# Order of the first loads, splits and copies, a transposed stick-breaking product, and a last norm with a quarter row

## What was changed

It does seven things. (1) The small vectors are issued after the load of the fifth unit instead of the fourth. (2) VectorE forms the low part of that unit ahead of the rotation of the queries, and the value chunk accumulates in banks 6 and 7 (the p transposes move to banks 0 and 1), so that TensorE works on values before it transposes each tile of queries. (3) ScalarE copies keys and values ahead of its last split of that stage, in the order first key tile, values, second key tile; VectorE takes the maxima of the first pair ahead of its last split. (4) The stick-breaking product has the values as its stationary operand, and its two heads come out in the two halves of the partitions, already transposed; ScalarE and VectorE split it block by block, and its eight transposes go. (5) The last unit's last half row is done in two quarters, the first of them ahead of the other pieces and the second into a bank of its own. (6) The sum of squares of the second tile has three parts, and GpSimd folds the last one in with one instruction. (7) The stores of the last rows are issued from other queues and with other cuts. Semaphores and numbering follow; those lines are left out below.

```diff
@@ -484,7 +486,7 @@
                         if u == RAW:
                             load_trig()
-                        if u == RAW + 1:
+                        if u == RAW + 2:
                             load_vectors()
@@ -535,9 +537,12 @@
                 load(u0 + 31, rows(w_mlp_out_2[0], 30, 2, 0, D), 2)
 
-                for t in range(T):
-                    sp.wait_ge(out_dve, t + 1)
-                    sp.dma_start(out[0, t * P:(t + 1) * P, 0:HALF], xn[:, t, 0:HALF]).then_inc(stored, 16)
+                sp.wait_ge(out_act, 1)
+                sp.dma_start(out[0, 0:P, HALF:D], xn[:, 0, HALF:D]).then_inc(stored, 16)
+                sp.wait_ge(out_dve, 1)
+                sp.dma_start(out[0, 0:P, 0:HALF], xn[:, 0, 0:HALF]).then_inc(stored, 16)
+                sp.wait_ge(out_dve, 2)
+                sp.dma_start(out[0, P:2 * P, 0:HALF + HALF // 4], xn[:, 1, 0:HALF + HALF // 4]).then_inc(stored, 16)
                 sp.wait_ge(stored, 16 * 2 * T)
@@ -628,10 +633,13 @@
                 norm_rstd(7)
                 for t in range(T):
-                    pool.wait_ge(sumsq_ready, 16 + 2 * t + 2)
+                    pool.wait_ge(sumsq_ready, 16 + 3 + t)
                     r = rstd[:, 16 + t:17 + t]
                     settle(pool.tensor_tensor(r, ssl[:, 2 * t:2 * t + 1], ssl[:, 2 * t + 1:2 * t + 2], ALU.add))
                     settle(pool.tensor_scalar(r, r, 1.0 / D, EPS, ALU.mult, ALU.add))
+                    if t:
+                        pool.wait_ge(sumsq_ready, 16 + 5)
+                        settle(pool.tensor_scalar(r, ssl[:, 4:5], 1.0 / D, r, ALU.mult, ALU.add))
                     pool.tensor_tensor(r, r, nhalf[:, 0:1], ALU.pow).then_inc(rstd_ready, 1)
@@ -907,14 +915,14 @@
                 for b in range(2):
                     act.wait_ge(pT_ready, b + 1)
-                    act.activation(phi[:, 2 * b:2 * b + 2, :].rearrange("p a c -> p (a c)"), ps[:, 6 + b, :], ACT.Copy)\
+                    act.activation(phi[:, 2 * b:2 * b + 2, :].rearrange("p a c -> p (a c)"), ps[:, b, :], ACT.Copy)\
                         .then_inc(phi_ready, 1)
                 ahead(u + 4)
+                copy_k(slice(0, 4), 0)
+                act.wait_ge(rstd_ready, 2)
+                v_copy(0, "qkv0.2", u + 5, 6)
+                copy_k(slice(0, 4), 1)
                 ahead(u + 5)
-                for t in range(T):
-                    copy_k(slice(0, 4), t)
-                act.wait_ge(rstd_ready, 2)
-                v_copy(0, "qkv0.2", u + 5, 0)
 
@@ -1069,6 +1077,11 @@
                     copy_T(ETs[:, 0:n], ps[:, TB, 0:n])
 
+                def sb_hi(s):
+                    pr, qt = SB_BLOCKS[s]
+                    act.wait_ge(o_ready, S_AT["S"] + s + 1)
+                    act.activation(ohi[:, pr, qt * P:(qt + 1) * P], ps[:, OB, 0:P], ACT.Copy).then_inc(sb_hi_ready, 1)
+
                 def dil_exp(s):
@@ -1096,14 +1109,14 @@
                     ahead(IN2[n][2])
                 for s in range(9):
+                    if s > 1:
+                        sb_hi(s - 2)
                     if s:
...
                     if s < 8:
                         sb_sigmoids(s)
-                    if s == 7:
-                        o_hi(0, 4, 8, 0, False)
                     ahead(IN2[5 + s][2])
-                o_hi(0, 4, 9, 1, False)
+                sb_hi(7)
                 preload(4, ACT.Exp)
@@ -1159,27 +1172,27 @@
                 mlp_iteration(15)
 
-                def last_squares(t, hf):
-
-                    act.wait_ge(h_ready, 4 * 7 + 2 * t + hf + 1)
-                    cols = slice(hf * HALF, (hf + 1) * HALF)
-                    act.activation(xn[:, t, cols], h[:, t, cols], ACT.Square, accum_out=ssl[:, 2 * t + hf:2 * t + hf + 1])\
-                        .then_inc(sumsq_ready, 1)
-
-                def last_half(t):
+                def last_squares(t, c0, c1, n, parts):
+
+                    act.wait_ge(h_ready, 4 * 7 + parts)
+                    act.activation(xn[:, t, c0:c1], h[:, t, c0:c1], ACT.Square, accum_out=ssl[:, n:n + 1]).then_inc(sumsq_ready, 1)
+
+                def last_half(t, c0, gains):
 
                     act.wait_ge(rstd_ready, 17 + t)
-                    act.wait_ge(gained, 2 * t + 2)
-                    act.activation(xn[:, t, HALF:D], pp[:, t, HALF:D], ACT.Copy, scale=rstd[:, 16 + t:17 + t]).then_inc(out_act, 1)
-                    act.wait_ge(out_act, t + 1)
-                    act.dma_start(out[0, t * P:(t + 1) * P, HALF:D], xn[:, t, HALF:D]).then_inc(stored, 16)
-
-                last_squares(0, 0)
-                last_squares(0, 1)
-                last_squares(1, 0)
-                last_half(0)
-                last_squares(1, 1)
-                last_half(1)
+                    act.wait_ge(gained, gains)
+                    act.activation(xn[:, t, c0:D], pp[:, t, c0:D], ACT.Copy, scale=rstd[:, 16 + t:17 + t]).then_inc(out_act, 1)
+
+                q = HALF // 2
+                last_squares(1, HALF, HALF + q, 2, 1)
+                last_squares(0, 0, HALF, 0, 2)
+                last_squares(0, HALF, D, 1, 3)
+                last_squares(1, 0, HALF, 3, 4)
+                last_squares(1, HALF + q, D, 4, 5)
+                last_half(0, HALF, 3)
+                last_half(1, HALF + q // 2, 5)
+                act.wait_ge(out_act, 2)
+                act.dma_start(out[0, P:2 * P, HALF + q // 2:D], xn[:, 1, HALF + q // 2:D]).then_inc(stored, 16)
 
@@ -1497,16 +1510,16 @@
 
                 u = U0["qkv0"]
+                ahead(u + 1)
                 for t in range(T):
                     rope_mul(0, t, "qkv0.0", u + 1, 0, 8)
-                ahead(u + 1)
                 ahead(u + 2)
...
                 for b in range(2):
                     dve.wait_ge(phi_ready, b + 1)
-                    dve.tensor_tensor(plo[:, 2 * b:2 * b + 2, :].rearrange("p a c -> p (a c)"), ps[:, 6 + b, :],
+                    dve.tensor_tensor(plo[:, 2 * b:2 * b + 2, :].rearrange("p a c -> p (a c)"), ps[:, b, :],
                                       phi[:, 2 * b:2 * b + 2, :].rearrange("p a c -> p (a c)").bitcast(F32), ALU.subtract)\
@@ -1521,8 +1534,8 @@
                 dve.tensor_scalar(subg, vecT[:, V_SUBLN:V_SUBLN + 1], 1.0 - LAM_INIT, None, ALU.mult).then_inc(vecs_ready, 1)
                 ahead(u + 4)
+                pair_max(0)
                 ahead(u + 5)
-                pair_max(0)
                 block_mix(0)
@@ -1675,10 +1688,12 @@
                     dve.tensor_tensor(pair(sba), pair(sbp), sbc[:, :, SEQ - nk + 1:SEQ + 1], ALU.mult).then_inc(mix_ready, 1)
 
-                def sb_out(s):
+                def sb_lo(s):
                     pr, qt = SB_BLOCKS[s]
-                    dve.wait_ge(o_ready, S_AT["S"] + s + 1)
-                    dve.tensor_copy(xn[:, qt, 2 * pr * HD:(2 * pr + 2) * HD], ps[:, OB, 0:2 * HD]).then_inc(o_read, 1)
+                    cols = slice(qt * P, (qt + 1) * P)
+                    dve.wait_ge(sb_hi_ready, s + 1)
+                    dve.tensor_tensor(olo[:, pr, cols], ps[:, OB, 0:P], ohi[:, pr, cols].bitcast(F32), ALU.subtract)\
+                        .then_inc(o_read, 1)
 
@@ -1714,19 +1729,16 @@
                     if s < 8:
                         sb_block(s)
-                    if s == 7:
-                        o_lo(0, 4, 8, 0, False)
                     ahead(IN2[5 + s][2])
+                    in2_evac(5 + s)
                     if s:
-                        sb_out(s - 1)
-                    in2_evac(5 + s)
-                o_lo(0, 4, 9, 1, False)
+                        sb_lo(s - 1)
                 for s in range(9):
...
                         dil_sum(s)
                     if s == 7:
-                        o_lo(4, 2, 10, 0, False)
+                        o_lo(4, 2, 8, 0, False)
                     if s == 8:
@@ -1801,34 +1813,39 @@
                 dve.wait_ge(gfin_loaded, 16)
 
-                def last_residual(t, hf):
-
-                    dve.wait_ge(r2_ready, t + 1)
-                    res_done("mlp", u0 + 31, t, hf)
-                    v = h[:, t, hf * HALF:(hf + 1) * HALF]
-                    dve.scalar_tensor_tensor(v, ps[:, 2 * t + hf, :], r2[:, t:t + 1], v, ALU.mult, ALU.add).then_inc(h_ready, 1)
-
-                def last_gain(t, hf):
-
-                    cols = slice(hf * HALF, (hf + 1) * HALF)
-                    dve.wait_ge(h_ready, 4 * 7 + 2 * t + hf + 1)
-                    dve.tensor_tensor(pp[:, t, cols], h[:, t, cols], gfin[:, cols], ALU.mult).then_inc(gained, 1)
-
-                def last_half(t):
+                def last_residual(t, bank, c0, c1):
+
+                    v = h[:, t, c0:c1]
+                    dve.scalar_tensor_tensor(v, ps[:, bank, 0:c1 - c0], r2[:, t:t + 1], v, ALU.mult, ALU.add).then_inc(h_ready, 1)
+
+                def last_gain(t, c0, c1, parts):
+
+                    dve.wait_ge(h_ready, 4 * 7 + parts)
+                    dve.tensor_tensor(pp[:, t, c0:c1], h[:, t, c0:c1], gfin[:, c0:c1], ALU.mult).then_inc(gained, 1)
+
```

(77 more changed lines are left out.)

## The program it belongs to

```python
# layer 1, differential attention: q, k and v from the normed rows
q, k, v = jnp.split(h @ w_qkv, 3, axis=-1)
q = apply_rope(q.reshape(B, S, 2 * H, d), cos, sin)
k = apply_rope(k.reshape(B, S, 2 * H, d), cos, sin)
s = jnp.einsum('bqhd,bkhd->bhqk', qb, k) * scale
...
# layer 3, stick-breaking attention, one block of 128 queries, 8 heads of 64
z = jnp.einsum('bhqd,bhkd->bhqk', q_blk, kt) * scale
log_one_minus = jnp.where(causal, jax.nn.log_sigmoid(-z), 0.0)
suffix = lax.cumsum(log_one_minus, axis=3, reverse=True) - log_one_minus
a = jnp.where(causal, jnp.exp(jax.nn.log_sigmoid(z) + suffix), 0.0)
o = jnp.einsum('bhqk,bhkd->bhqd', a, vt)
merged = g_a * (o_a @ w_up_dil[layer]) + g_b * (o_b @ w_up_sb[layer])
...
x = x + jnp.square(jax.nn.relu(h2 @ w_mlp_in[layer])) @ w_mlp_out[layer]
# the end
y = xf * lax.rsqrt(jnp.mean(xf * xf, axis=-1, keepdims=True) + RMS_EPS)
return y * g
```

## Where the time went without the edit

| | |
|---|---|
| median of three runs | 1053.93 us |
| the profiled execution, its span | 1053.4 us, 1051.7 us |
| TensorE matmul busy | 1037.2 us (99%) |
| VectorE busy | 769.6 us (73%) |
| ScalarE busy | 606.9 us (58%) |
| GpSimd busy | 67.4 us (6%) |
| chain that ended last | TensorE 89%, VectorE 7%, ScalarE 2%, issue 1% |
| mean granted TensorE clock | 0.998 of full speed |

### Its profile

The page is one execution under the profiler, slowest core; times in us unless marked ns, Lnnn a source line. Parts: engine busy times, 40 slices in busy tenths (PEclk is TensorE's granted clock), DMA queues, the critical chain, the costliest instruction groups (busy, mean ns, idle before and its releaser), DMA issues.

```text
span 1051.7 us, 15657 instructions
## 1 busy us (share of the span) xinstructions
PE 1037.2 (99%) x5934; PEld 893.0 (85%) x5934; DVE 769.6 (73%) x1065; ACT 606.9 (58%) x921; POOL 67.4 (6%) x134
## 2 busy tenths in 40 slices
PE   9999999999999999999999999999999999999997
PEld 7777888888888878888888888999899988888886
DVE  6977678988887865669988787865656587655654
ACT  6577767665566657667656567634343665444442
POOL 1000010000000034200000000500000000000000
PEclk9999999999999999999999999999999999999999
DMA  8633445665645422536666555564443355565541
GB/s 304 236 118 120 129 160 192 211 193 197 199 160 200 159 87 77 173 128 200 202 198 198 181 180 181 187 195 140 143 147 132 116 174 183 191 205 194 172 148 40
DMA packets 114639, 177.42 MB, mean 169 GB/s; under 512 B 3419, under 2 KB 85524, under 8 KB 114580
## 3 DMA queue, kind: packets, MB, share of 16 engines
q1 hardware_dynamic: 113316, 173.93, 49.8%
q10 hardware_dynamic: 1264, 2.69, 0.8%
HBM read 175.56 MB, written 1.05 MB: 168 GB/s over the span
## 4 chain that ended last, share of the span: by engine, by line
PE 89%; DVE 7%; ACT 2%; issue 1%; DMA 0%; POOLq 0%; POOL 0%; ACTq 0%; SPq 0%; DVEq 0%
PE ps L1839 85%; DVE wlo L1199 3%; PE ps L1947 1%; PE ps L2367 1%; ACT whi L648 1%; PE ps L2131 0%; PE ps L1993 0%; DVE scr L1360 0%; PE ps L2494 0%; DMA scr<-in_attn_norm 0%; DVE scr L1349 0%; DVE scr L1344 0%; PE ps L2111 0%; DVE scr L1367 0%; DVE h L1257 0%
## 5 line engine op out<-in xcount | busy, mean ns | idle before, releaser
L1199 DVE TENSOR_TENSOR wlo<-raw,whi 128x2048 fp32r<-128x2048 f32 x148 | 337.6, 2287 | 55.6 <-ACT whi L648 55.3
L1839 PE MATMUL ps<-xs,whi 128*128 128x512 f32 (+1 forms) x1536 | 336.2, 352 | 0.0
L1839 PEld LDWEIGHTS ps<-xs,whi 128*128 128x128 f32 x1536 | 267.4, 189 | 39.6 <-issue 1.4
L648 ACT ACTIVATE whi<-raw 128x2048 fp32r<-128x2048 f32 x148 | 280.9, 1909 | 24.8 <-PE ps L1839 14.9
L1839 PE MATMUL ps<-xs,wlo 128*128 128x256 f32 x1248 | 202.4, 283 | 0.0
L1839 PE MATMUL ps<-whi,xs 128*128 128x512 f32 (+1 forms) x576 | 182.7, 394 | 2.2 <-DVE wlo L1199 2.0
L1839 PEld LDWEIGHTS ps<-xs,wlo 128*128 128x128 f32 x1248 | 175.2, 191 | 2.9
L1839 PEld LDWEIGHTS ps<-whi,xs 128*128 128x128 f32 x576 | 107.0, 189 | 24.8 <-DVE wlo L1199 2.2
L1839 PE MATMUL ps<-whi,ohi 128*128 128x512 f32 x368 | 124.9, 398 | 0.0
L1839 PE MATMUL ps<-whi,olo 128*128 128x512 f32 x368 | 122.2, 390 | 0.0
L1839 PE MATMUL ps<-wlo,ohi 128*128 128x512 f32 x368 | 122.0, 390 | 0.0
(11 more groups left out here) (187 smaller groups left out, 985.8 us busy)
## 6 DMA issues: line engine op xcount, KB each, us to landing
raw<-in_ffn_w_up SPq DMA_DIRECT2D x44, 1024.0 KB, 5.1
raw<-in_w_in SPq DMA_DIRECT2D x23, 1024.0 KB, 5.3
raw<-in_ffn_w_down SPq DMA_DIRECT2D x22, 1024.0 KB, 4.9
raw<-in_w_mlp_in SPq DMA_DIRECT2D x16, 1024.0 KB, 5.4
raw<-in_w_mlp_out SPq DMA_DIRECT2D x16, 1024.0 KB, 4.9
raw<-in_diff_w_qkv SPq DMA_DIRECT2D x11, 1024.0 KB, 6.2
raw<-in_ple_w_gate SPq DMA_DIRECT2D x8, 1024.0 KB, 4.9
raw<-in_swa_w_qkv SPq DMA_DIRECT2D x6, 1024.0 KB, 5.3
```

The source lines that it names most:

```text
L648: act.activation(whi[:, u % RING, :], raw[:, u % RAW, :], ACT.Copy).then_inc(hi_ready, 1)
L1199: dve.tensor_tensor(wlo[:, u % RING, :], raw[:, u % RAW, :], whi[:, u % RING, :].bitcast(F32), ALU.subtract).then_inc(lo_ready, 1)
L1839: return pe.matmul(o, l, r, start=start, stop=stop, skip_group_check=True)
```

## Expected

TensorE, busy 99% of the span, was taken to bound the kernel; 1.7 (start) + 1.5 (stick-breaking) + 1.1 (tail) = 4.3 us off 1053.93 gave 1049.6 us, 8 times in 10 between 1047.8 and 1052.4.

## Timing with the edit

About level: a run takes 0.38% less time than it did.

The changed kernel took 1049.72 us (median of 6 runs), where the kernel before took 1053.55 us beside it: 3.8 us less, a ratio of 0.9962 with a 95% interval of 0.9949 to 0.9975. It is faster by over 0.2%, and 0.1 us above the 1049.6 us that were forecast.

What follows compares the result with a forecast made beforehand.

Steps and rivals of the forecast that it cites:

- The start: First stage: loading the fifth weight unit earlier and forming its low part first wins back 1.7 us.
- wait of 2.0 us: At the start: TensorE waits 2.0 us for a unit's low part, formed only after two rotary products.
- The price: At the start: small vectors issued some 5 us later, next unit right behind them; neither should reach TensorE.
- The stick-breaking stage: Product comes out already transposed: eight transposes and a 0.5 us wait go, together 1.5 us.
- Eight transposes: In the stick-breaking stage: four took about 0.56 us, so dropping eight gives 1.1 us.
- The tail: From last residual to issue of last store, 4.1 us: 1.2 us less, minus 0.1 us, so 1.1 us.
- shorter residual: In the tail: a quarter row behind the last product in place of a half shortens the residual by 0.3 us.
- shorter squares: In the tail: a quarter row behind the last product in place of a half shortens the squares by 0.3 us.
- squares that no longer wait behind a copy: In the tail: the squares are no longer held up behind a copy, 0.5 us.
- one GpSimd step fewer: In the tail: GpSimd has one step less to do, 0.3 us.
- splitting the last product: In the tail: dividing the last product costs 0.1 us.
- The forecast's slower case: Delayed vectors and next unit land 6 us or more late; about 8 us stall, 1057 us; slower given 0.04.

Runs made afterwards that it cites:

- second comparison: The changed kernel, unaltered, run again for a trace beside the kernel before (1053.73 us): 1049.45 us, 4.28 us less, ratio 0.9956.

## Looking back

### Why the prediction came out, and where terms were mis-sized

The main cause of the measured 3.8 us (4.3 us in a second comparison) is that TensorE, which is busy 99% of the span, waits less for its operands in the first 56 us and lost eight transposes with the wait ahead of them later; a shorter last norm gives the rest. Each part put back alone, in that second comparison, made the changed kernel slower by 1.75 us (the order of the start), 1.63 us (the stick-breaking product) and 0.68 us (the tail). That adds to 4.06 of the 4.28 us there, so no large dependence of the parts on each other shows.

- **The start, forecast 1.7 us out of a wait of 2.0 us, measured 1.75 us by the medians and 1.46 us in the traces (from TensorE's first transpose to its first mixed attention block); right in size, not in its parts.** The wait of 2.0 us for the fifth weight unit's low part went entirely. Two things were not foreseen. First, 1.1 us of the lead went into a new wait, because VectorE's next split of 2.28 us now stands between the maxima and the mix of the first attention pair. With that split moved behind the mix the wait vanished, the block came 2.78 us sooner than with the old order of the start, and the kernel took 1048.67 us: the lead to be had was larger than the forecast's 2.0 us. Second, the forecast named the earlier load of the fifth unit but gave it no share, and counted the later issue of the small vectors as a price only. With the vectors alone put back ahead of that unit, the unit landed later, VectorE's low part began 0.83 us later, TensorE reached the first attention block 0.83 us later, and the kernel took 1050.66 us; so over half of the 1.46 us comes with the order of the loads. The lead that was not counted and the wait that was not counted had opposite signs, and that they came to about the forecast's size is luck.
- **The price, small vectors issued some 5 us later, forecast harmless: right.** The first of them is issued 4.7 us later (16.62 us, where it was 11.90), TensorE passes their transposes with no wait, and the sixth unit, which is issued behind them, was hardly held up: ScalarE starts on it 24.61 us after TensorE's first transpose, where it was 24.52 us.
- **The stick-breaking stage, forecast 1.5 us, measured 1.63 us.** In the trace the stage takes 70.65 us from its first block's transposes to those of the next stage, and 72.38 us with the product put back: 1.73 us. Eight transposes (1.1 us) and a wait of 0.47 us go, as forecast; these two add to 1.6 us, where the forecast wrote 1.5. The products themselves were left out of the sum. They give some (eight take 0.66 us, where they took 1.00), and the smaller blocks cost 0.1 us more each; together that is the 0.1 us that is left. Eight weight loads of 64 columns take 0.42 us, and four of 128 columns, in the same trace, 0.42 us. The Trainium skill, in "TensorE: Matmul & The Clock Gate", section "Step-by-step: what each phase is for", says that the time of a weight load goes with its column count; the trace agrees.
- **The tail, forecast 1.1 us, measured 0.68 us: two terms were mis-sized, and the sum was wrong too.** The forecast had 0.3 us each for a shorter residual and shorter squares, 0.5 us for squares that no longer wait behind a copy, and 0.3 us for one GpSimd step fewer. These add to 1.4 us; it wrote 1.2, and took off 0.1 for splitting the last product. From the end of the last product to the issue of the last store it is 3.29 us, and 4.20 us with the old tail, and the gain of 0.91 us is made up otherwise. The residual and the squares gave about what was forecast (0.47 us in place of 0.75, and 0.50 in place of 0.72). The wait ahead of the squares fell from 0.54 to 0.27 us only: the last quarter's squares no longer wait behind the copy, but behind the squares of the half row ahead of them, until 1041.97 us. The GpSimd step was worth nothing: from the end of the last sum of squares to the scaling it takes 1.36 us (1042.47 to 1043.83), and 1.33 us with the old tail. The last part of the sum comes only 0.4 us after the part before it, and GpSimd is still at the steps of that earlier part until 1042.69 us, so what was to be out of the way still stands in the way. Smaller scaling, which the forecast left out, gave 0.1 us. After the issue 0.23 us go back, as the stores take 3.13 us to the end of the span in place of 2.90.
- **The forecast's slower case**, a stall of about 8 us on delayed vectors, did not come.

The total of 1049.6 us met 1049.72 us with some luck. The forecast's own terms add to 1.7 + 1.6 + 1.3 = 4.6 us and not to the 4.3 us that it took off; it took them off 1053.93 us, where the kernel before took 1053.55 us beside the changed one; and the start's two errors partly cancelled, while the stick-breaking stage made up for some of the tail.

### What to carry to other kernels

When one engine is busy 99% of the span, gains come from its few waits, but a split that is moved out of the way of one consumer lands ahead of the next: look for the first work that the moved piece now delays, and put the piece behind that too. Issue a large load that starts a chain ahead of a row of small ones that nobody wants yet. Taking a step out of the end of a chain helps only if that step is done by the time the last input comes: here its input came 0.4 us ahead, and its two GpSimd operations took 0.6 us.

### What the runs showed of the hardware that was not expected

- Products with a stationary operand of 64 columns follow each other faster than those with 128: eight end to end took 0.66 us with 128 moving columns, against 1.00 us with 128 stationary and 64 moving. Going over to them costs something: from the start of the product ahead to that of the first one with 64 columns it was 0.21 us (758.78 to 758.99), and to that of the first one with 128 columns 0.12 us (759.22 to 759.34, with the old product).
- The order of the loads went with how far runs of one kernel lay apart. With the vectors ahead of the fifth unit the runs spread over 2.7 us (the kernel before, 19 runs of the second comparison), 3.0 us (the start put back, 11 runs) and 2.4 us (the loads alone put back, 8 runs); with the vectors behind it, over 0.6 us (the change, 4 runs), 1.6 us (the stick-breaking product put back, 9), 1.2 us (the tail put back, 5) and 0.9 us (the split moved, 5). A part of it goes with TensorE's mean granted clock: of the 19 runs of the kernel before, the seven at 0.996 or 0.997 took 1054.51 to 1055.31 us and the twelve at 0.998 took 1052.63 to 1054.06 us, and no run with the vectors behind the fifth unit was below 0.998. But the runs with the loads alone put back spread over 2.4 us at 0.998 and 0.999. That the landing of that unit varies from run to run would explain the rest; no trace here shows several runs of one kernel, so the cause stays open.
